# One more weight slot during the rounds, paid for with smaller state, constant and prologue buffers

### Which function is being tuned?

```python
u = rmsnorm(x, norm_pre_mix)
proj = u @ w_in                                  # 8 mLSTM heads and 8 gated DeltaNet heads of 128
# group A: stabilised mLSTM, chunkwise:  C, n, m -> C1, n1, m1, hm
hm = rmsnorm(hm, m_norm) * sigmoid(mo)
# group B: causal conv of 4 taps, silu, then the delta rule by a triangular solve: S -> S1, og
og = rmsnorm(og, g_norm) * silu(gz)
x = x + rmsnorm(concat(hm, og) @ w_out, norm_post_mix)
g, up = split(rmsnorm(x, norm_pre_ffn) @ w_gate_up)   # 2048 x (2 x 5632)
x = x + rmsnorm((silu(g) * up) @ w_down, norm_post_ffn)
return y_prompt, y_sample, prompt states, sample states   # C, n, m, S and the conv rows of each
```

### What does the change do?

The ring of the rounds has 13 places where it had 12. Of the three places that came in during the FFN, one of the two over the states is gone, so that the ring is 21 places in all, as before. The room comes from four places: the prompt states are kept for two heads at a time (`h % 2`) where they were kept for all eight, with a wait of ScalarE and VectorE for the store two heads back; the identity of three tiles is no longer among the constants, and GpSimd fills `uinv` from the single identity in two operations; three rows of the prologue lie in the work area of the rounds; the unused `m_mix` is dropped and the work area is cut to 10,240 words for each partition.

```diff
+M_ROOM = 10240
-    cols["ident3"] = np.concatenate([np.eye(P)[:, :n] for _, _, n in TILE], 1)
-RAW_SLOTS, HI_SLOTS = 12, 2
+RAW_SLOTS, HI_SLOTS = 13, 2
-STATES_AT = (MIX_AT + 1, MIX_AT + 2)
+STATES_AT = (MIX_AT + 1,)
-        j_ctx = ExitStack()
-        row_c = sb("row_c", [H, 2, T], F32, j_ctx)
-        valid = sb("valid", [H, 2, TU], F32, j_ctx)
-        rows_b = sb("rows_b", [H, B_W], F32, j_ctx)
-        j_ctx.close()
-        p_states = sb("p_states", [P, H, CNS], F32, s_ctx)
+        p_states = sb("p_states", [P, 2, CNS], F32, s_ctx)
-        ctx.enter_context(nc.sbuf_tensor("states_room", [P, 2 * H * CNS], F32))
+        ctx.enter_context(nc.sbuf_tensor("states_room", [P, (H + 2) * CNS], F32))
...
-        hm, hsq, m_mix = l_("hm", [P, P]), l_("hsq", [P, P]), l_("m_mix", [P, OWN])
+        hm, hsq = l_("hm", [P, P]), l_("hsq", [P, P])
+        row_c, valid, rows_b = r_("row_c", [H, 2, T]), r_("valid", [H, 2, TU]), r_("rows_b", [H, B_W])
-        ctx.enter_context(nc.sbuf_tensor("m_room", [P, 10400], F32))
+        ctx.enter_context(nc.sbuf_tensor("m_room", [P, M_ROOM], F32))
...
-                pool.tensor_tensor(uinv[:, 0:T], C("ident3"), C("ident3"), ALU.mult).then_inc(*g_pool.step("ui"))
+                two = ident.unsqueeze(1).to_broadcast([P, 2, P])
+                pool.tensor_tensor(uinv[:, 0:2 * P].rearrange("p (t n) -> p t n", t=2), two, two, ALU.mult)
+                pool.tensor_tensor(uinv[:, 2 * P:T], ident[:, 0:OWN], ident[:, 0:OWN], ALU.mult).then_inc(*g_pool.step("ui"))
...
-                pool.dma_start(O["p_states"][:, h, :], p_states[:, h, :]).then_inc(states_out, 16)
+                pool.dma_start(O["p_states"][:, h, :], p_states[:, h % 2, :]).then_inc(states_out, 16)
...
-                m("cp", p_states[:, h, 0:CN], b7[:, 0:CN], ACT.Copy, (m_pe, h, "st"), dep=False)
+                if h >= 2:
+                    act.wait_ge(states_out, 16 * 2 * (h - 1))
+                m("cp", p_states[:, h % 2, 0:CN], b7[:, 0:CN], ACT.Copy, (m_pe, h, "st"), dep=False)
...
-                g("sp", stt, p_states[:, h, CN:CNS], chunk[:, 1, :], kept(K_EG + OWN_P - 1, 1), b6[:, 2 * P:3 * P], ALU.mult, ALU.add, dep=False)
+                if h >= 2:
+                    dve.wait_ge(states_out, 16 * 2 * (h - 1))
+                g("sp", stt, p_states[:, h % 2, CN:CNS], chunk[:, 1, :], kept(K_EG + OWN_P - 1, 1), b6[:, 2 * P:3 * P], ALU.mult, ALU.add, dep=False)
```

### Where does the old version spend its time?

The page is one execution under the profiler, slowest core; times in us unless marked ns, Lnnn a source line. Parts: engine busy times, 40 slices in busy tenths (PEclk is TensorE's granted clock), DMA queues, the critical chain, the costliest instruction groups (busy, mean ns, idle before and its releaser), DMA issues.

```text
span 839.9 us, 11392 instructions; the slowest of 8 cores (834.4 to 839.9 us)
## 1 busy us (share of the span) xinstructions
PE 714.3 (85%) x4472; PEld 432.5 (51%) x4472; DVE 283.0 (34%) x723; ACT 222.6 (27%) x570; POOL 40.2 (5%) x113
## 2 busy tenths in 40 slices
PE   4899999999999999999989899776666766766676
PEld 3696988879797887879354233121111111111122
DVE  6855664746566574645242200000000000000002
ACT  6543544635444452543222110000000000000001
POOL 1021010101010020100100000000000000000000
PEclk9999999999999999999999899999999999999998
DMA  8999956563736655473999999999999999999993
GB/s 257 338 308 344 292 173 234 161 224 117 257 135 164 227 171 204 122 292 112 284 340 324 338 345 347 334 345 338 350 334 348 334 349 334 349 336 349 343 341 149
DMA packets 34522, 231.85 MB, mean 276 GB/s; under 512 B 4653, under 2 KB 5045, under 8 KB 7333
## 3 DMA queue, kind: packets, MB, share of 16 engines
q1 hardware_dynamic: 33013, 227.43, 78.7%
q0 software_dynamic: 1312, 3.65, 2.9%
q10 hardware_dynamic: 144, 0.04, 0.0%
HBM read 228.62 MB, written 2.49 MB: 275 GB/s over the span
## 4 chain that ended last, share of the span: by engine, by line
PE 55%; DMA 38%; ACT 3%; DVE 2%; SPq 1%; issue 1%; ACTq 0%; DVEq 0%
PE psum L843 32%; DMA raw<-in_w_gate_up 23%; DMA raw<-in_w_down 12%; PE psum L847 8%; PE psum L849 7%; PE psum L848 7%; DMA raw<-in_w_in 3%; ACT sg L621 1%; ACT whi L443 1%; SPq L514 1%; SPq L521 0%; PE psum L967 0%; PE psum L1071 0%; PE psum L1059 0%; DVE wlo L449 0%
## 5 line engine op out<-in xcount | busy, mean ns | idle before, releaser
L843 PE MATMUL psum<-raw,u 128*36 128x512 f32 x656 | 157.8, 614 | 64.4 <-DMA raw<-in_w_gate_up 61.3
L847 PE MATMUL psum<-u_hl,whi 128*128 128x276 f32 x512 | 162.7, 318 | 2.9 <-DVE wlo L449 2.9
L849 PE MATMUL psum<-u_hl,wlo 128*128 128x276 f32 x512 | 149.3, 292 | 0.0
L848 PE MATMUL psum<-u_hl,whi 128*128 128x276 f32 x512 | 149.0, 291 | 0.0
L843 PEld LDWEIGHTS psum<-raw,u 128*36 128x36 f32 x656 | 35.3, 114 | 182.4 <-DMA raw<-in_w_gate_up 111.3
L847 PEld LDWEIGHTS psum<-u_hl,whi 128*128 128x128 f32 x512 | 98.0, 191 | 11.9 <-issue 6.8
L848 PEld LDWEIGHTS psum<-u_hl,whi 128*128 128x128 f32 x512 | 98.0, 191 | 0.0
L849 PEld LDWEIGHTS psum<-u_hl,wlo 128*128 128x128 f32 x512 | 97.5, 191 | 0.0
L843 PE MATMUL psum<-raw,fh 128*36 128x512 f32 x304 | 71.9, 598 | 25.8 <-DMA raw<-in_w_down 25.8
L1189 DVE TENSOR_SCALAR gu_rows<-psum,r_ffn 36x512 f32<-36x512 f32 x11 | 8.3, 757 | 240.6 <-PE psum L843 240.6
L449 DVE TENSOR_TENSOR wlo<-raw,whi 128x1024 fp32r<-128x1024 f32 x64 | 80.1, 1259 | 6.5 <-ACT whi L443 6.4
(11 more groups left out here) (252 smaller groups left out, 747.3 us busy)
## 6 DMA issues: line engine op xcount, KB each, us to landing
raw<-in_w_gate_up SPq DMA_DIRECT2D x82, 1024.0 KB, 32.6
raw<-in_w_in SPq DMA_DIRECT2D x64, 1024.0 KB, 7.8
raw<-in_w_down SPq DMA_DIRECT2D x37, 1024.0 KB, 32.9
raw<-in_w_out SPq DMA_DIRECT2D x16, 1024.0 KB, 6.6
raw_states<-in_w_down SPq DMA_DIRECT2D x6, 1024.0 KB, 32.7
raw_states<-in_w_gate_up SPq DMA_DIRECT2D x6, 1024.0 KB, 33.0
x_t<-in_x_t SPq DMA_DIRECT2D x4, 552.0 KB, 8.8
bcast<-gate_rows POOLq DMA_DIRECT2D x7, 202.5 KB, 6.1
```

Of the source, the lines that this page charges most:

```text
L843: return pe.matmul(out, a, b, start=start, stop=stop, skip_group_check=True)
L847: pe.matmul(out, w_high, u_hl[:, k, 0, :], start=start, stop=False)
L848: pe.matmul(out, w_high, u_hl[:, k, 1, :], start=False, stop=False)
L849: return pe.matmul(out, w_low, u_hl[:, k, 0, :], start=False, stop=stop)
```

### What were the times without the change?

| | us |
|---|---|
| time before, median of 3 (844.41 to 893.72) | 844.94 |
| the profiled execution's own time | 841.75 |
| its span, the slowest core (834.4 to 839.9 over the cores) | 839.9 |
| TensorE busy, matmuls | 714.3 (85%) |
| VectorE busy | 283.0 (34%) |
| ScalarE busy | 222.6 (27%) |
| GpSimd busy | 40.2 (5%) |

### What was predicted before the run?

The prediction took the full weight stream from about 400 us to bound the end, with TensorE the limit in the rounds. One unit's 3.1 us came off: 844.94 - 3.1 = 841.9 us; predicted 842.0 us, range 839.5 to 845.0.

### What happened to the run time?

Run time went down by 0.53%.

| | before | after |
|---|---|---|
| median of the timed runs, us | 844.41 | 839.28 |
| ratio, with its 95% interval | | 0.9947 (0.9936 to 0.9959) |
| the profiled execution's own time | 841.75 | 841.23 |
| its span, the slowest core | 839.9 | 839.4 |

The ratio is worth 4.5 us of 844.4 (3.5 to 5.4). The two profiled executions lie only 0.5 us apart, because the one of before is among the fastest of its kernel and the one of after among the slowest. So the traces are read for their form, and sizes are taken from the timed runs and from means over the eight cores.

A forecast was written before the change was run, and what follows sets the result against it.

The forecast's parts named there:

- What bounds the end: From about 400 us to the last w_down unit at 826 us, DMA is full at some 343 GB/s; TensorE tail follows.
- What the change does to it: Before the burst at about 398.5 us: the twelfth w_out unit waits only for the last-but-one w_in unit, landing while DMA idles.
- The size: In the full stream to the end: one unit less, 1.05 MB at 343 GB/s, so 3.06 us, all coming off.
- Where the lead might have been lost: Around 460 to 480 us, during the norms: one unit fewer in flight of 21 places; a dry DMA would cancel the gain.
- The side costs: In the rounds: stores issued a whole round before the new waits; second GpSimd operation adds a few tenths of a microsecond.
- The way to the other side: Late `uinv` fill or new waits, about 0.5 us in each of eight, and DMA runs dry: 844.9 + 4 = 849 us.

### Why was the prediction right, and what it left out?

The kernel became 0.5% faster: ratio 0.9947 (0.9936 to 0.9959), from 844.4 to 839.3 us. The main cause is the head start of one weight unit in a stream that is full from the end of the projections to the end of the kernel. With the thirteenth place there but held back until the last projection unit was done, all else as in the changed kernel, the ratio went back to 0.9995 (0.9982 to 1.0007). The changed kernel itself had 0.9960 (0.9943 to 0.9977) on the same chip.

The forecast was 842.0 us, with a range of 839.5 to 845.0. The median of 839.3 us lies 0.2 us below that range. The measured ratio, taken on the 844.9 us from which the forecast started, gives 840.5 us, inside it. So the mechanism was right, and the gain came out somewhat larger than the sum.

**What bounds the end.** Said: the weight stream is full at 343 GB/s from about 400 us to the last w_down unit, with a short tail of TensorE behind it. It held for the most part. After the change the DMA share is 0.99 to 1.00 from 430 us on in the stretches looked at on the slowest core, the last w_down unit lands at 824.4 us, and the span ends 15 us later. The rate from 480 to 820 us is 339 to 341 GB/s on every core. From 410 to 430 us it is only 313 GB/s at a share of 1.00 (means of the cores; 317 GB/s at 0.99 before), so a share near 1 does not give the rate. The Trainium skill, "HBM Reference", Specifications (TRN2), has about 358 GB/s for each core as its share of the memory. The 341 GB/s of the slowest core in this trace, with all eight cores reading, lies 5% below it.

**What the change does to it.** Said: the twelfth w_out unit no longer waits for the last w_in unit and goes out earlier, into a stretch where the DMA has room, while the burst comes at the same time. It held: its issue moved from 398.2 to 389.9 us on the slowest cores, 13 w_out units are issued before x_own in place of 12, and the burst is at 395.6 us against 395.7 (means of the cores). The DMA share is 0.30 from 390 to 400 us on the slowest core, and 0.40 from 380 to 390 us as a mean of the eight.

**The size.** Said: 1.05 MB at 343 GB/s, 3.06 us. Holding back the one place cost 3.0 us (some 1 to 5), and holding back three, so that the rounds had ten, cost 8.7 us (some 7 to 11), 2.9 us for each. In the traces three units lengthened the full stretch by 9.3 us, 3.10 for each. A single unit changed it by 1.9 us only, on both chips, with a spread of some 4 us between cores, so the size rests on the run with three. By that run the term was sized rightly. The total came out at 4.5 us (3.5 to 5.4) in the first measurement and at 3.4 us (2.0 to 4.9) on a second chip. The sum of 3.1 us lies just outside the first interval. With the savings of memory alone the kernel took 0.9995 (0.9980 to 1.0009) of its time before, so 0.4 us may come from them; 3.1 and 0.4 make 3.5 us, which is the lower end of the first interval and the middle of the second. With 20 places in all and 13 in the rounds the gain was 4.9 us (3.3 to 6.4). Whether the remaining microsecond is real stays open: the runs that take the change apart were all made on the second chip, where it did not show.

**Where the lead might have been lost.** Said: with 21 places in all as before, a unit that lies ready longer leaves one fewer in flight between 460 and 480 us, and the DMA could run dry. The first half held, the second did not come. A unit issued there landed after 23.4 us before and 19.9 us after, which is about one unit less in flight (means of the cores). The queue was deep enough for that. With one place fewer still, 20 in all, it was 16.0 us, the DMA share from 460 to 480 us was 0.99 though SyncE issued nothing from 457 to 468 us, and the gain was whole (0.9942, 0.9924 to 0.9961). At 3.1 us for each unit, 16.0 us are about five units, the landing one among them (an estimate), so some four more lay ahead of it right after the pause. This is why the dropped place over the states cost nothing that can be seen. How many more could be dropped was not tested.

**The side costs.** Said: the new waits for the stores come a whole round late, and GpSimd's second operation adds a few tenths of a microsecond off the path. It held in sum: GpSimd's small operations at a head (the fill of `uinv` and four copies) went from 2.17 to 2.55 us, and neither VectorE nor TensorE shows a wait for GpSimd. The waits for the stores are not among the releasers of the two operations that write the prompt states. All that ends idle time in front of them is TensorE, 17.9 us after and 17.7 us before, and it is all in front of ScalarE's copy, as its waits after the change show (us in total, times, longest):

```profile
ACT p_states L618 <- PE psum L842: 17.9, 8, 3.2
```

**The way to the other side.** Said: late fills and waits of 0.5 us for each head with a dry DMA, 849 us. None of its three conditions came: the fills and the waits held nothing up, and the DMA share stayed at 0.99 or more from 460 to 480 us on every core.

### What carries over to other kernels?

Where a phase with idle DMA is followed by a phase in which the DMA is full to the end, price a buffer at the bytes that it lets land before the boundary, divided by the full rate. Here that was 2.9 to 3.1 us for each megabyte, in line from 10 to 13 places. Buffers that appear only after the boundary brought nothing that could be measured, since the queue already bridged the pauses in issuing. The trace shows this as a DMA share near 1 over the pause, and the time from issue to landing of the units just behind the pause tells how much was still queued. It has to be read there: over the whole kernel that time is some 33 us, in this stretch 16 to 23 us. So memory is best moved from the late phase to the early one. What paid for it here (smaller constants, double-buffered outputs) cost nothing that could be measured, as the engine with the extra work mostly idles.

### What was not expected of the hardware?

GpSimd idles for 41 us ahead of its small operations at a head, and the second of them shows about 1.2 us, whichever it is. Before the change this was the copy of 128x6 elements (1.18 us) behind the fill of `uinv`; after it, the second fill of 128x36 (1.22 us), while the same copy of 128x6 fell to 0.18 us, and the first fill, seven times as large as the second, took 0.61 us. In the group of all such fills from 100 to 400 us of the changed kernel (busy us, mean ns, idle before) it shows in all six:

```profile
L565 POOL TENSOR_TENSOR uinv<-cst 128x36 f32<-128x36 f32 x6 | 7.3, 1221 | 0.0
L564 POOL TENSOR_TENSOR uinv<-cst 128x256 f32<-128x256 f32 x6 | 3.6, 608 | 242.6 <-PE psum L842 242.6
```

Such a row says little of the operation that it names. GpSimd's spans are rough, and neither what the time goes into nor whether the idle time has a part in it was tested.

The full stream also differs from chip to chip: the changed kernel's took 425.9 us on the first and 430.7 us on the second, 1.1% more. Its rate from 480 to 820 us was 340.3 and 337.5 GB/s (means of the cores). Only ratios to a kernel run on the same chip can be compared.
